# Depthwise convolution wholly on VectorE in four rotating channel tiles

## The edit

GpSimd no longer takes part in the convolution. VectorE does all four tiles, one step per tap and tile, in the order tile 0, 1, 2, 3, so 124 steps a layer instead of 93. A step now waits for the step four before it, where it was three. The steps are spread anew: three a unit from 51 to 57, then two in a unit with a top-k round and four in the others, so that the last falls in unit 87 instead of 91. The semaphores between the two engines go.

```diff
-DVE_TILES = 3
-CONV_AT = 56
-
-DVE_CONV = [(51, 1), (52, 1), (53, 1), (54, 1), (55, 1)] + [(n, 2 + n % 2) for n in range(56, 92)]
 TOPK_AT = 58
+C_TILES = CONV // P
+
+
+def conv_share(n):
+
+    if n < TOPK_AT:
+        return 3
+    return 2 if (n - TOPK_AT) % 3 == 0 and n < TOPK_AT + 3 * (TOPK // 8) else 4
+
+
+DVE_CONV = [(n, conv_share(n)) for n in range(51, 92)]
...
                         if i == 0:
                             pe.wait_ge(conv_done, here.next("conv_done"))
-                            pe.wait_ge(conv_rest, here.next("conv_rest"))
...
-                    k, c = divmod(i, DVE_TILES)
+                for i in range(done, min(done + dict(DVE_CONV).get(n, 0), TAPS * C_TILES)):
+                    k, c = divmod(i, C_TILES)
...
-                        dve.sem_inc(conv_start, 1)
...
-                        settle(DVE_TILES - 1)
+                        settle(C_TILES - 1)
...
-                    if i == TAPS * DVE_TILES - 1:
+                    if i == TAPS * C_TILES - 1:
                         settle()
                         dve.sem_inc(conv_done, 1)
...
-                k = n - CONV_AT
-                if k in range(TAPS):
-                    c = DVE_TILES
-                    if k == 0:
-                        pool.wait_ge(conv_start, here.next("conv_start"))
-                        alone()
-                        link(pool.tensor_scalar(conv_acc[:, c], uT[:, c, 0:SEQ], tapT[:, c, 0:1],
-                                                tapT[:, c, TAPS:TAPS + 1], ALU.mult, ALU.add))
-                    else:
-                        link(pool.tensor_scalar(tap_part[:, :], uT[:, c, k:k + SEQ], tapT[:, c, k:k + 1], None,
-                                                ALU.mult))
-                        ins = pool.tensor_tensor(conv_acc[:, c], conv_acc[:, c], tap_part[:, :], ALU.add)
-                        if k < TAPS - 1:
-                            link(ins)
-                        else:
-                            ins.then_inc(conv_rest, 1)
```

More of the change, by code:

```diff
@@ L158 @@
               "tp_hi": 78, "score": 28, "sc0": 15, "sc1": 14, "squared": 24, "x_new": 20,
-              "dve_step": 153, "pool_step": 106, "gain_in": 48, "mem_in": 32, "front_in": 16 * FRONT_DMAS,
+              "dve_step": 184, "pool_step": 46, "gain_in": 48, "mem_in": 32, "front_in": 16 * FRONT_DMAS,
               "ln_in": 32, "bias_in": 32 * CB, "parked": 32, "x_back": 16, "mean_ready": 3, "rstd_ready": 3,
@@ L163 @@
               "glu_here": 1, "glu_tanh": 1, "glu_done": 1, "pad_ready": 1, "conv_done": 1,
-              "conv_start": 1, "conv_rest": 1, "ln_stat": 1,
+              "ln_stat": 1,
               "ln_root": 1, "ln_done": 1, "ln_scaled": 1, "y_tanh_ready": 1, "swish_done": 1, "rows_here": 5,
@@ L174 @@
 }
-assert sum(count for _, count in DVE_CONV) >= TAPS * DVE_TILES
+assert sum(count for _, count in DVE_CONV) >= TAPS * C_TILES
 class Place:
@@ L270, in build @@
         y_tok = at("y_tok", [P, T, CONV], X + 6 * kb)
-        tap_part = at("tap_part", [P, SEQ], X + 10 * kb)
         y_tanh = at("y_tanh", [P, T, CONV], X + 12 * kb)
@@ L408, in build @@
         pad_ready = sem("pad_ready")
-        conv_start = sem("conv_start")
         conv_done = sem("conv_done")
-        conv_rest = sem("conv_rest")
         ln_stat = sem("ln_stat")
@@ L437, in build @@
                  "relu_ready", "relu_used", "causal_done", "chosen", "glu_here", "glu_tanh", "glu_done",
-                 "pad_ready", "conv_done", "conv_start", "conv_rest", "ln_stat", "ln_root", "ln_done", "ln_scaled",
+                 "pad_ready", "conv_done", "ln_stat", "ln_root", "ln_done", "ln_scaled",
                  "y_tanh_ready",
@@ L1122, in conv_steps @@
                 done = sum(count for at_, count in DVE_CONV if at_ < n)
-                for i in range(done, min(done + dict(DVE_CONV).get(n, 0), TAPS * DVE_TILES)):
-                    k, c = divmod(i, DVE_TILES)
+                for i in range(done, min(done + dict(DVE_CONV).get(n, 0), TAPS * C_TILES)):
+                    k, c = divmod(i, C_TILES)
                     if i == 0:
```

## What the kernel has to compute

```python
a, gte = jnp.split(glu_in + conv_in_b, 2, axis=-1)
u = a * jax.nn.sigmoid(gte)
y = lax.conv_general_dilated(
    u, conv_w[:, None, :].astype(u.dtype), window_strides=(1,),
    padding=[(CONV_WIDTH - 1, 0)], dimension_numbers=('NWC', 'WIO', 'NWC'),
    feature_group_count=CONV_CH) + conv_b
y = layer_norm(y, ln_g, ln_b)
return jax.nn.silu(y)
```

## Where the time went without the edit

| | before |
|---|---|
| median of three runs | 2988.55 us |
| profiled execution: span | 2989.6 us |
| TensorE busy | 2917.6 us, 98% |
| VectorE busy | 1748.7 us, 58% |
| ScalarE busy | 1355.1 us, 45% |
| GpSimd busy | 318.0 us, 11% |
| mean granted TensorE clock | 0.995 |
| TensorE idle between 225 and 330 us | 17.5 us |

### Its profile

One profiled execution on the slowest core, in us unless ns is written; L12 is line 12 of the kernel. 1 busy time (PEld: TensorE's weight loads), 2 busy tenths in 40 slices (PEclk: granted clock), 3 DMA queues, 4 the chain that ended last, 5 costly groups with the idle time before them and its releaser, 6 DMA issues.

```text
span 2989.6 us, 38386 instructions
## 1 busy us (share of the span) xinstructions
PE 2917.6 (98%) x13120; PEld 2389.9 (80%) x13120; DVE 1748.7 (58%) x1849; ACT 1355.1 (45%) x1673; POOL 318.0 (11%) x329
## 2 busy tenths in 40 slices
PE   7998899999999999999999989999999999999998
PEld 6776788888888888888877767888888888888887
DVE  4689655556555555555545896555565545555554
ACT  5443654444443444434445436444444434344443
POOL 1158300000000000000020682000000000000000
PEclk9999999999999999999999999999999999999999
DMA  7544456565655656555564444666556565565653
GB/s 270 187 162 131 151 170 210 192 228 197 203 185 191 191 188 188 189 188 190 186 220 169 149 141 145 183 208 225 197 200 202 188 190 190 186 192 185 196 184 127
DMA packets 274090, 558.65 MB, mean 187 GB/s; under 512 B 13168, under 2 KB 13168, under 8 KB 271376
## 3 DMA queue, kind: packets, MB, share of 16 engines
q1 hardware_dynamic: 266384, 523.53, 53.1%
q0 software_dynamic: 5888, 30.02, 3.4%
q10 hardware_dynamic: 1664, 3.15, 0.3%
HBM read 550.37 MB, written 6.29 MB: 186 GB/s over the span
## 4 chain that ended last, share of the span: by engine, by line
PE 88%; DVE 6%; issue 4%; ACT 1%; DMA 1%; DVEq 0%; POOL 0%; ACTq 0%; POOLq 0%
PE acc L545 28%; PE acc L547 28%; PE acc L546 28%; DVE conv_acc L1136 3%; PE tp L558 3%; PE sc L601 1%; DVE lo L1075 1%; ACT hi L805 1%; PE tp L617 1%; DMA conv_bias<-in_conv_o_b 1%; DVE index L1154 0%; DVE index L1218 0%; DMA pos_i<-in_positions 0%; DVE head_sum L1257 0%; DVE s_buf L1166 0%
## 5 line engine op out<-in xcount | busy, mean ns | idle before, releaser
L1075 DVE TENSOR_TENSOR lo<-raw,hi 128x1024 fp32r<-128x1024 f32 (+1 forms) x1008 | 1237.6, 1230 | 1191.9 <-ACT hi L805 1182.9
L805 ACT ACTIVATE hi<-raw 128x1024 fp32r<-128x1024 f32 (+1 forms) x1008 | 1055.7, 1048 | 1489.4 <-PE acc L547 1485.3
L545 PE MATMUL acc<-hi,hT_hi 128*128 128x512 f32 x2304 | 924.7, 401 | 34.5 <-DVE lo L1075 34.4
L547 PE MATMUL acc<-hi,hT_lo 128*128 128x512 f32 x2304 | 903.6, 392 | 0.0
L546 PE MATMUL acc<-lo,hT_hi 128*128 128x512 f32 x2304 | 902.9, 392 | 0.0
L545 PE MATMUL acc<-hi,bT_hi 128*128 128x512 f32 x1408 | 556.4, 395 | 0.0
L547 PE MATMUL acc<-hi,bT_lo 128*128 128x512 f32 x1408 | 548.8, 390 | 0.0
L546 PE MATMUL acc<-lo,bT_hi 128*128 128x512 f32 x1408 | 548.5, 390 | 0.0
L545 PEld LDWEIGHTS acc<-hi,hT_hi 128*128 128x128 f32 x2304 | 436.0, 189 | 133.2 <-DVE lo L1075 44.6
L547 PEld LDWEIGHTS acc<-hi,hT_lo 128*128 128x128 f32 x2304 | 435.6, 189 | 93.9
L546 PEld LDWEIGHTS acc<-lo,hT_hi 128*128 128x128 f32 x2304 | 436.7, 190 | 87.0
(11 more groups left out here) (223 smaller groups left out, 1689.1 us busy)
## 6 DMA issues: line engine op xcount, KB each, us to landing
raw<-in_w_in SPq DMA_DIRECT2D x160, 1024.0 KB, 5.0
raw<-in_w_up SPq DMA_DIRECT2D x128, 1024.0 KB, 5.2
raw<-in_w_down SPq DMA_DIRECT2D x128, 1024.0 KB, 5.1
raw<-in_w_out SPq DMA_DIRECT2D x32, 1024.0 KB, 5.1
raw<-in_w_mem_kv SPq DMA_DIRECT2D x16, 1024.0 KB, 5.1
raw<-in_w_attn_o SPq DMA_DIRECT2D x16, 1024.0 KB, 5.1
raw<-in_w_conv_o SPq DMA_DIRECT2D x8, 1024.0 KB, 5.1
raw<-in_w_mem_o SPq DMA_DIRECT2D x8, 1024.0 KB, 5.1
```

What stands on the lines that cost most here:

```text
L545: pe.matmul(o, a1, w1, start=first and dk == 0, stop=False)
L547: mm = pe.matmul(o, a2, w1, start=False, stop=last and dk == 1)
L805: act.activation(hi[:, u % 4, :, 0:w], raw[:, c, 2 * (u % 2):2 * (u % 2) + 2, 0:w], ACT.Copy).then_inc(hi_ready, 1)
L1075: dve.tensor_tensor(lo[:, u % 4, :, 0:w], raw[:, u // 2, 2 * (u % 2):2 * (u % 2) + 2, 0:w], hi[:, u % 4, :, 0:w].bitcast(F32), ALU.subtrac ...
```

## Forecast, written ahead of the run

TensorE paces most of the kernel, but VectorE some 100 us a layer. Convolution steps falling from 57.6 to 55 us and 6 us from lo give about 9 us a layer, 18 us in all: 2970 us, range 2955 to 2986 us.

## Timing with the edit

Run time stayed within half a per cent, down by 0.26%.

| | before | after |
|---|---|---|
| median of seven runs each | 2988.41 us | 2980.85 us |
| lowest to highest | 2987.88 to 2989.80 us | 2978.14 to 2983.58 us |
| ratio, 95% interval | | 0.9974, 0.9964 to 0.9985 |
| profiled execution: span | 2989.6 us | 2981.9 us |
| VectorE busy | 1748.7 us | 1740.6 us |

The kernel is 7.6 us faster, 0.25%. That is the direction that was forecast, and the time lies in the stated range, 2955 to 2986 us, but the gain is less than half of the 18 us. The profiled execution after is the slowest of its seven runs, 2983.58 us. VectorE's busy time fell by 8.1 us, close to what the kernel gained.

The account below looks back on a forecast made before the run.

Parts of the forecast that it names:

- the 18 us: Whole kernel: forecast gain over both layers, 9 us a layer, giving 2970 us.
- VectorE paces the stretch: Where the convolution runs: the order of VectorE's work, not TensorE's, sets the pace for some 100 us a layer.
- the steps were long because of GpSimd: VectorE's convolution steps: two take 1.35 us beside a busy GpSimd, 0.88 us with it idle, so 0.44 us each.
- The rival: Convolution steps slow from their own addressing or spacing: 17 us a layer lost, 3022 us; slower by over 0.2% given 0.10.
- lo falls from 1.39 to 1.23 us: VectorE's subtraction that makes lo: shorter over the roughly 40 units that ran beside GpSimd, 6 us a layer.
- 124 steps need 55 us: VectorE's convolution in each layer: all 124 steps need 55 us where the recorded 90 needed 57.6 us.
- not by 9 us: VectorE's load in each layer: claimed to fall by about 9 us, taken as the gain a layer.
- ten steps, 4 us, could move into free time at the front: Three steps a unit from the first unit on move about ten steps, 4 us, to where VectorE had slack.
- the earlier end, ahead of the heads, would help: End of the convolution: last steps end four units sooner, before the attention heads crowd in; no size given.

## Review

### Why the direction was right and the size was not

The main cause of the outcome: GpSimd's share of the convolution had slowed VectorE, and taking it away gives back about as much as the added steps cost and a little more. With all of GpSimd's taps but the first left out of the kernel before and nothing added, the kernel took 2961.8 us, 26.4 us less than before; with the fourth tile's steps done on VectorE and the steps spread over the same units, 51 to 91, it took 2981.0 us, 19.1 us more. The difference, 7.3 us, is the gain of the change, measured at 2988.4 to 2980.9 us.

- That VectorE paces the stretch and that its load decides: right. Its busy time fell by 8.1 us and the kernel's time by 7.6 us; with only GpSimd's taps left out they fell by 33.2 and 26.4 us.
- That the steps were long because of GpSimd, 0.68 us beside it and 0.44 us without: right. Four in a row take 1.67 us after. The rival, that they are slow by themselves and the time goes to 3022 us, is refuted; GpSimd's old instructions put beside four tiles on VectorE, with no use for their result, cost 31.9 us.
- That lo falls from 1.39 to 1.23 us, 6 us a layer: this is the step that failed. Its mean in the stretch fell to 1.354 us only, and all lo together from 1237.6 to 1234.1 us, 1.8 us a layer. The error was to put the whole excess down to the part of GpSimd's work that the change removes. Of the 8.4 us by which lo was too long in the first layer's stretch of the kernel before, 3.1 us stood beside GpSimd's convolution and 4.9 us beside the part that stays, the large multiplications of the heads by their norm and gain, of 1.9 to 3.2 us each for 128x1024 elements. The forecast named this work as staying, and gave it no price. With those left out of the changed kernel, the mean of lo was 1.236 us and the time 2962.5 us. The 1.39 us of before were a mean over both, and the undisturbed lo was read where GpSimd did neither.
- That 124 steps need 55 us: too little. They take 58.6 us a layer (57.1 us, and 1.5 us for the first taps), since some also stand beside the head multiplications. Before, all 93 took 58.8 us, so the convolution's load fell by 0.2 us, where 2.6 us was forecast, from a comparison with 90 of the 93. With lo's 1.8 us, and 2.2 us on the index steps, because the long multiplication that had met them now meets a lo, VectorE's load fell by 4 us a layer and not by 9 us.
- That ten steps, 4 us, could move into free time at the front: half right, and not part of the 18 us. They were not free, since the kernel is 2.4 us behind the one before at unit 56 of each layer, 0.24 us a step. With those steps done between units 56 and 87 instead they cost 0.37 us each, and the kernel took 2985.4 us, 4.6 us more. How much of the 4.6 us is due to the steps is open: in its trace the granted clock fell twice where the changed kernel's did not, for 1.6 us each, and once the other way round, for 1.8 us.
- That the earlier end, ahead of the heads, would help: no gain in time was measured. With the steps spread to unit 91 as before, the kernel took 2981.0 us, the same as the change. In its trace it was 1.5 us ahead of the changed kernel at unit 92 of each layer, when all steps were done, and lost that by unit 95, where its granted clock fell.

What is left open: the head multiplications were only left out, so how much of their 18.4 us another place or another engine for them would give was not tried. And the granted clock fell for some 3 us in different places in the kernels; how much of a difference of 1 to 2 us a layer belongs to the order of the steps, how much to where those falls come, and what brings them on, was not tested.

### What to carry to other kernels

Before work is moved from GpSimd to VectorE, split the excess of VectorE's instructions by the GpSimd instruction that each one overlaps: only the part beside the instructions that go away comes back, and a mean over a stretch hides which part that is. An instruction on GpSimd that nobody waits for is not free if it reads SBUF while a busy VectorE works on two SBUF tensors; here 26 to 32 us for some 140 us of GpSimd work. Price an added instruction by the place it gets (some 0.2 us to 0.4 us here for the same step), not by its length alone.

### What the runs showed of the hardware

The holding up looks like a wait for the other engine's whole instruction: a lo that started 0.03 us after a 2.39 us multiplication on GpSimd took 3.45 us instead of 1.23 us, and so ended 1.09 us behind it. It is not every GpSimd instruction: the power over 128x8 elements, recorded as 2.57 us long, delayed nothing. In the trace of the changed kernel two index steps inside it take 0.87 us, as beside an idle GpSimd. The Trainium skill, page "SBUF — State Buffer", section "Summary: rules for kernel authors", says that where VectorE has two SBUF inputs and the GpSimd operation reads SBUF, the second one to issue is blocked until the first finishes. The trace agrees for the large multiplications. For the small one it does not, taken by the recorded length; whether GpSimd was done with SBUF long before that record ends, no run here shows.

GpSimd was held up in turn: in the kernel before, its 60 products had a mean of 1.26 us and its 60 sums 1.09 us, where the shortest in the trace are 0.92 and 0.72 us.

The spread of the changed kernel's runs, 2978.1 to 2983.6 us, goes roughly with the granted clock: 0.998 in the fastest, 0.995 in the slowest, but 0.996 in the one of 2980.0 us and 0.997 in the one of 2982.2 us. A few microseconds between two single runs of such a kernel say nothing. What brings a fall of the clock on stays open. Over the 6 us from lo of unit 92 in the first layer it was 0.73 in the kernel before, 1.00 in the changed one and 0.72 in the changed one with GpSimd's old instructions put back, with TensorE busy for 4.38 or 4.39 us in all three. In the 4 us ahead it was busy for 3.23, 3.29 and 3.56 us, and in the 6 us ahead of those for 4.15, 6.00 and 6.00 us.
